# A two-layer transformer step on one core: decay rows of a chunked scan loaded step by step, and a small projection placed later

### What is the reference?

```python
def _ssd_scan(xs, dt, A, Bm, Cm, h0, return_y):
    ...
    a_cs = jnp.cumsum(jnp.moveaxis(a, 2, -1), axis=-1)
    states = jnp.einsum('bclgn,bcgrl,bclgrp->bcgrpn', Bc, decay_to_end, x)
    ...                                    # scan over chunks -> h_prev
    seg = a_cs[..., :, None] - a_cs[..., None, :]
    Lm = jnp.exp(jnp.where(lower, seg, -jnp.inf)).astype(xs.dtype)
    cb = jnp.einsum('bclgn,bcsgn->bcgls', Cc, Bc)
    y_diag = jnp.einsum('bcgls,bcgrls,bcsgrp->bclgrp', cb, Lm, x)
    y_off = jnp.einsum('bclgn,bcgrpn,bcgrl->bclgrp', Cc, ..., jnp.exp(a_cs).astype(xs.dtype))
    return (y_diag + y_off).reshape(Bsz, L, H, P), h_last
# forward and backward scan, summed with d_skip * xs; then the gated norm:
    u = (y.reshape(Bsz, L, SSD_WIDTH) * jax.nn.silu(z))
    u = u * lax.rsqrt(jnp.mean(u * u, axis=-1, keepdims=True) + NORM_EPS)
```

### What does the change do?

The rows of forward decays go into one buffer and those of backward decays into two; the exponent operation writes from there into the ER buffers. Rows of step n + 1 are asked for right after the exponents of step n, each step alone, and not for two steps at a time. The wait for ER to be free moves from the load to the exponents. Squares (ScalarE) and the gate multiply (VectorE) of a chunk follow its end by no extra step; the scratch of the squares is TY[2], so GpSimd waits for them. On VectorE and GpSimd the end of a chunk comes ahead of the step's own selection and product. And the dt projection is woven in half a step count later: its first part comes after two pieces of the projection, not ahead of the first.

```diff
-        def load_rows(act, g, n):
+        def load_rows(act, g, n, d):
...
-            if k == 0:
+            if k == 0 and d == 0:
                 act.wait_ge(*at("acD"))
+            elif k == 0:
                 act.wait_ge(*at("gam", 5, 1))
                 act.wait_ge(*at("full", ("row", 5, 1)))
-            if k > 2:
-                act.wait_ge(*at("yd", (k - 3) // 8, (k - 3) % 8 // 2, (k - 3) % 2))
-                act.wait_ge(*at("sel", (k - 3) // 8, (k - 3) % 8))
-            for d in range(2):
-                act.dma_start(r3(rows_of(k, d), 128), acsD[...].partition_broadcast(128)).then_inc(
-                    *up(S(f"rb_in{2 * (k % 3) + d}"), ("rb", g, n, d), by=16))
+            elif d == 0:
+                act.wait_ge(*now(S("act_er")))
+            elif k > 1:
+                act.wait_ge(*at("sel", (k - 2) // 8, (k - 2) % 8))
+            act.dma_start(r3(rows_of(k, d), 128), acsD[...].partition_broadcast(128)).then_inc(
+                *up(S(f"rb_in{d + d * (k % 2)}"), ("rb", g, n, d), by=16))
 
         def rows_of(k, d):
-            return (RB if d else ER)[k % 3]
+            return RB[1 + k % 2 if d else 0]
 
         def act_exponents(act, g, n):
...
+            if k > 2:
+                act.wait_ge(*at("yd", (k - 3) // 8, (k - 3) % 8 // 2, (k - 3) % 2))
             for d in range(2):
                 act.wait_ge(*at("rb", g, n, d))
...
-                    act.activation(r_[:, one_head], r_[:, one_head], ACT.Identity, bias=col, scale=1.0).then_inc(
+                    act.activation((r_ if d else ER[k % 3])[:, one_head], r_[:, one_head], ACT.Identity, bias=col, scale=1.0).then_inc(
...
+            for d in range(2):
+                load_rows(act, g, n + 1, d)
...
         def act_chunks(act, g):
-            for n in range(2):
-                load_rows(act, g, n)
+            for d in range(2):
+                load_rows(act, g, 0, d)
             for n in range(5):
...
                 if n == 4:
-                    act_two_exponents(act, g, 0)
+                    act_exponents(act, g, 0)
                 yield
             for n in range(10):
-                if n % 2 == 0 and n < 8:
-                    if n:
-                        load_rows(act, g, n + 1)
-                        act_two_exponents(act, g, n)
-                if n == 8:
-                    act_square_z(act, g, 1)
-                elif n == 6:
-                    act_square_z(act, g, 0)
+                if n < 7:
+                    act_exponents(act, g, n + 1)
                 if n < 8:
                     act_decays(act, g, n)
+                if n >= 2:
+                    act_second(act, g, n - 2)
                 yield
-            for c in (2, 3):
-                act_square_z(act, g, c)
...
-        def act_two_exponents(act, g, n):
-            act_exponents(act, g, n)
-            act_exponents(act, g, n + 1)
-            load_rows(act, g, n + 2)
-
-        def act_square_z(act, g, c):
+        def act_second(act, g, n):
+            c, hq = divmod(n, 2)
+            if hq == 0:
+                return
             act.wait_ge(*at("u", g, c))
-            if g:
-                act.wait_ge(*at("yD", 4 * g - 2))
-            if M.count.get(id(S("act_uu")), 0):
-                act.wait_ge(*now(S("act_uu")))
-            act.activation(yTb[0], zs2[g % 2][:, c, :], ACT.Square, ...
+            act.wait_ge(*at("ty3", g, c))
+            act.activation(TY[2], zs2[g % 2][:, c, :], ACT.Square, ...
...
 def dve_chunks
             for n in range(10):
+                if n >= 2:
+                    dve_second(dve, g, n - 2)
                 if n < 8:
                     dve_first(dve, g, n)
-                if n >= 5:
-                    dve_join(dve, g, n - 4)
                 if n >= 2:
-                    dve_second(dve, g, n - 2)
+                    dve_join(dve, g, n - 2)
                 yield
-            dve_join(dve, g, 7)
...
 def pool_chunks
             for n in range(10):
+                if n >= 2:
+                    pool_second(pool, g, n - 2)
                 if n < 8:
                     pool_first(pool, g, n)
-                if n >= 2:
-                    pool_second(pool, g, n - 2)
                 yield
...
 def pool_second
+            if c or g:
+                pg, pc = (g, c - 1) if c else (g - 1, 3)
+                pool.wait_ge(*at("uu", pg, pc))
             pool.wait_ge(*at("skip", g, c))
...
-            weave(take(proj, 5), pe_dt(pe), 0.5, 1.0)
+            weave(take(proj, 5), pe_dt(pe), 0.5)
```

More of the change, by code:

```diff
@@ L1189, in load_rows @@
             k = n_of(g, n)
-            if k == 0:
+            if k == 0 and d == 0:
                 act.wait_ge(*at("acD"))
+            elif k == 0:
                 act.wait_ge(*at("gam", 5, 1))
                 act.wait_ge(*at("full", ("row", 5, 1)))
-            if k > 2:
-                act.wait_ge(*at("yd", (k - 3) // 8, (k - 3) % 8 // 2, (k - 3) % 2))
-                act.wait_ge(*at("sel", (k - 3) // 8, (k - 3) % 8))
-            for d in range(2):
-                act.dma_start(r3(rows_of(k, d), 128), acsD[32 * d + h0:32 * d + h0 + 4, c * 128:(c + 1) * 128].partition_broadcast(128)).then_inc(
-                    *up(S(f"rb_in{2 * (k % 3) + d}"), ("rb", g, n, d), by=16))
+            elif d == 0:
+                act.wait_ge(*now(S("act_er")))
+            elif k > 1:
+                act.wait_ge(*at("sel", (k - 2) // 8, (k - 2) % 8))
+            act.dma_start(r3(rows_of(k, d), 128), acsD[32 * d + h0:32 * d + h0 + 4, c * 128:(c + 1) * 128].partition_broadcast(128)).then_inc(
+                *up(S(f"rb_in{d + d * (k % 2)}"), ("rb", g, n, d), by=16))
         def rows_of(k, d):
-            return (RB if d else ER)[k % 3]
+            return RB[1 + k % 2 if d else 0]
         def act_exponents(act, g, n):
@@ L1252, in act_chunks @@
                 act_z_guess(act, g)
-        def act_two_exponents(act, g, n):
-            act_exponents(act, g, n)
-            act_exponents(act, g, n + 1)
-            load_rows(act, g, n + 2)
-        def act_square_z(act, g, c):
-            act.wait_ge(*at("u", g, c))
-            if g:
-                act.wait_ge(*at("yD", 4 * g - 2))
-            if M.count.get(id(S("act_uu")), 0):
-                act.wait_ge(*now(S("act_uu")))
-            act.activation(yTb[0], zs2[g % 2][:, c, :], ACT.Square, bias=0.0, scale=1.0, accum_out=ssy[:, c:c + 1]).then_inc(
+        def act_second(act, g, n):
+            c, hq = divmod(n, 2)
+            if hq == 0:
+                return
+            act.wait_ge(*at("u", g, c))
+            act.wait_ge(*at("ty3", g, c))
+            act.activation(TY[2], zs2[g % 2][:, c, :], ACT.Square, bias=0.0, scale=1.0, accum_out=ssy[:, c:c + 1]).then_inc(
                 *up(S("act_uu"), ("uu", g, c)))
@@ L3076, in sp_program @@
             weave(sp_bc(sp), sp_ada_rest(sp), 1)
-            weave(sp_proj(sp, 0), sp_dt(sp), 0.5, 1.0)
+            weave(sp_proj(sp, 0), sp_dt(sp), 0.5)
             for g in range(3):
@@ L3132, in act_program @@
             proj = act_proj(act, 0)
-            weave(take(proj, 5), act_dt(act), 0.5, 1.0)
+            weave(take(proj, 5), act_dt(act), 0.5)
             filler = chain(proj, *[act_proj(act, g) for g in (1, 2, 3)], act_na_qk(act, 0), act_na_qk(act, 1))
@@ L3169, in dve_program @@
             proj = dve_proj(dve, 0)
-            weave(take(proj, 5), dve_dt(dve), 0.5, 1.0)
+            weave(take(proj, 5), dve_dt(dve), 0.5)
             filler = chain(proj, *[dve_proj(dve, g) for g in (1, 2, 3)], dve_na_qk(dve, 0), dve_na_qk(dve, 1, 0))
```

### What did one profiled run look like?

One profiled execution on the slowest core, in us unless ns is written; L12 is line 12 of the kernel. 1 busy time (PEld: TensorE's weight loads), 2 busy tenths in 40 slices (PEclk: granted clock), 3 DMA queues, 4 the chain that ended last, 5 costly groups with the idle time before them and its releaser, 6 DMA issues.

```text
span 3911.4 us, 33012 instructions
## 1 busy us (share of the span) xinstructions
PE 3627.2 (93%) x12600; PEld 1750.7 (45%) x12600; DVE 1151.3 (29%) x2612; ACT 767.0 (20%) x1772; POOL 428.8 (11%) x393
## 2 busy tenths in 40 slices
PE   8999999999999798788888788999999989999999
PEld 3555555444444433233332344555444545454444
DVE  3355656333201303110111034433221144432211
ACT  2135454223201200000000022222110122221100
POOL 0003324011000000000000002101220021012200
PEclk9899999999999899999999999999999999999999
DMA  8413223112224599999999961012222211122220
GB/s 282 154 61 97 87 72 103 49 56 87 65 65 178 212 409 409 409 409 409 409 409 409 409 236 54 27 44 81 85 76 74 76 54 38 38 92 77 74 81 27
DMA packets 302209, 634.08 MB, mean 162 GB/s; under 512 B 32554, under 2 KB 145818, under 8 KB 301798
## 3 DMA queue, kind: packets, MB, share of 16 engines
q1 hardware_dynamic: 241278, 592.28, 40.7%
q10 hardware_dynamic: 60776, 39.70, 3.7%
HBM read 625.50 MB, written 10.24 MB: 163 GB/s over the span
## 4 chain that ended last, share of the span: by engine, by line
PE 55%; DMA 17%; DVE 3%; SPq 1%; issue 1%; POOL 0%; ACT 0%; DVEq 0%
PE psum L308 27%; DMA arena<-in_w_exp_up_dram 7%; DMA arena<-in_w_exp_gate_dram 6%; PE psum L1638 6%; PE psum L2441 5%; PE psum L2898 4%; PE psum L2934 4%; DMA arena<-in_w_exp_down_dram 4%; PE psum L1462 2%; PE psum L2919 1%; PE psum L1490 1%; PE psum L2367 1%; PE psum L1471 1%; SPq L277 1%; PE psum L2833 1%
## 5 line engine op out<-in xcount | busy, mean ns | idle before, releaser
L308 PE MATMUL psum<-arena 128*128 128x512 f32 (+1 forms) x3200 | 1302.9, 565 | 2.6 <-POOL arena L2040 2.4
L308 PEld LDWEIGHTS psum<-arena 128*128 128x128 f32 x3200 | 609.8, 193 | 675.3 <-issue 653.0
L2441 PE MATMUL psum<-arena 128*64 128x512 f32 x3072 | 692.9, 597 | 141.7 <-DMA arena<-in_w_exp_up_dram 77.1
L2441 PEld LDWEIGHTS psum<-arena 128*64 128x64 f32 x3072 | 232.4, 136 | 583.3 <-issue 567.5
L1638 PE MATMUL psum<-arena 128*128 128x512 f32 x768 | 351.0, 612 | 0.0
L810 PE MATMUL psum<-arena 128*128 128x512 f32 (+1 forms) x768 | 255.9, 491 | 1.1 <-DVE arena L550 1.1
L1638 PEld LDWEIGHTS psum<-arena 128*128 128x128 f32 x768 | 147.0, 195 | 193.4 <-issue 192.5
L1570 DVE CUSTOM_DVE_ANT_0 arena<-psum,arena 128x512 f32<-128x512 f32 (+3 forms) x224 | 113.9, 546 | 391.2 <-PE psum L1462 391.0
L2977 POOL TENSOR_SCALAR arena<-arena 128x512 f32<-128x512 f32 x88 | 138.6, 1576 | 697.7 <-ACT arena L2956 697.7
L810 PEld LDWEIGHTS psum<-arena 128*128 128x128 f32 x768 | 144.4, 191 | 107.9 <-issue 96.1
L2983 DVE SCALAR_TENSOR_TENSOR arena<-arena 128x512 f32<-128x512 f32 x88 | 66.2, 752 | 426.5 <-POOL arena L2977 426.5
(11 more groups left out here) (276 smaller groups left out, 2909.4 us busy)
## 6 DMA issues: line engine op xcount, KB each, us to landing
arena<-in_w_exp_gate_dram SPq DMA_DIRECT2D x128, 1024.0 KB, 18.6
arena<-in_w_exp_up_dram SPq DMA_DIRECT2D x128, 1024.0 KB, 18.5
arena<-in_w_exp_down_dram SPq DMA_DIRECT2D x128, 1024.0 KB, 18.5
arena<-in_w_in_dram SPq DMA_DIRECT2D x64, 1024.0 KB, 5.2
arena<-in_w_up_dram SPq DMA_DIRECT2D x88, 512.0 KB, 4.9
arena<-in_w_ada_dram SPq DMA_DIRECT2D x24, 1024.0 KB, 9.1
arena<-in_w_down_dram SPq DMA_DIRECT2D x20, 1024.0 KB, 5.1
arena<-acs_scratch ACTq DMA_DIRECT2D x64, 256.0 KB, 4.6
```

Source lines behind the costliest of these rows:

```text
L308: mm = pe.matmul(shaped(b, l, r), l, r, start=kt == 0, stop=kt == nkt - 1)
L2441: mm = pe.matmul(banks[n][64 * j:64 * j + 64, :], lhs[:, kt, 64 * j:64 * j + 64], w, start=kt == 0, stop=kt == 2 * nkb - 1)
```

### How fast was the old version?

| | |
|---|---|
| time, median of 3 runs | 3913.21 us (3911.12 to 3913.76) |
| the profiled execution: time, span | 3913.21 us, 3911.4 us |
| busy share: TensorE, VectorE, ScalarE, GpSimd | 93%, 29%, 20%, 11% |
| TensorE busy, 300 to 600 us (most of the scan) | 94.03, 94.13, 93.56 of each 100 us |
| granted clock there | 0.97 |
| DMA share there | 0.30 to 0.32 |

### What did the forecast say?

TensorE was taken to bound the time in the scan stage. 13 us won at the last-pair waits, less 4.5 for the dt projection and 2 for group 3, gave about 7 us faster: 3906 us, range 3891 to 3920.

### Faster or slower?

The kernel now needs 0.76% more time.

The changed kernel takes 3942.66 us (median of 4 runs, 3939.9 to 3944.32) where the kernel before takes 3913.07 us: a ratio of 1.0076, 95% interval 1.0058 to 1.0093, so about 30 us slower. The profiled execution has a span of 3938.1 us.

What follows compares the result with a forecast made beforehand.

Steps and rivals of the forecast that it cites:

- added waits in the pairs with convolutions: Scan, part of the slower case: GpSimd's new order and the rows add waits there; no separate size; slower given 0.17.
- a gain of 13 us: Scan, last pair of a group: 2.8 us saved three times, and perhaps half of the slow-clock loss, about 13 us.
- The reading of the wait at the last pair: Last pair of a group: decay rows issued only after y(4) delay step 6's exponent, queued behind step 7; TensorE idles 4.36 us.
- GpSimd's wait at the last pair: Last pair of a group: skip terms added before step 7's product, operations chained, leave about 1.6 us of waiting.
- the strongest way to a slower kernel: GpSimd's order and rows keep or add waits, late dt chain costs its whole 8.5 us: about 3923 us; slower 0.17.
- The dt move, forecast as a loss of 4 to 5 us: dt projection behind two convolutions: gain of about 4 us, against 5 of waiting and 3.5 of slow clock.
- The wait of 5.75 us: dt chain on VectorE begins after the fourth convolution, covered by only one z tile (about 7 us): 5 us of waiting.
- The matmuls won more than forecast: dt projection: its 96 records, 19.75 us at the lower clock, would take 12 us behind two convolutions.
- The 64 convolution records at the start: Convolutions put ahead of the dt projection start at the low clock and give back some 3.5 us.
- The matmuls behind the new wait: After the wait for the late dt chain: 3.5 us lost to slow clock.
- The 2 us put down for the last group: Group 3 of the scan: two us more may be lost.
- the right second term: Slow clock of TensorE after a last-pair wait: 3.4 us each, about 8 us per wait in all; perhaps half saved.

### Why was the prediction wrong?

The forecast was 3906 us, 7 us faster; the change made the kernel 30 us slower (3942.66 us, ratio 1.0076).

**The main cause was not in the sum at all.** The change does the end of a chunk at once on three engines in a row: GpSimd's sums, VectorE's gate multiply, ScalarE's squares. Each of them works through its program in order, so each stands still at its link and holds what comes behind: in the scan VectorE waited 63.2 us for the sums, where it waited 20.2 before, and ScalarE 53.1 us for the gate multiply, where it did not wait for it at all before. Behind the squares stands the padding of the next convolution tile, the copy that ScalarE makes of it for VectorE. In one pair of steps it came 4.56 us after TensorE was done with the tile, and 0.04 us in the kernel before. From there VectorE's convolution, the selection, the exponential and GpSimd's product follow one after the other, until TensorE waits for the product: 12 times, 34.7 us, for 3 times and 13.4 us. Putting only the squares back (with their old scratch) won 0.49%, about 19 of the 30 us; the new chunk's end without the new rows, beside the dt move (the dt projection placed later), measured 1.0070. The prediction named added waits in the pairs with convolutions as a way to a slower kernel, through GpSimd's order and the rows, but gave them no price, and put nothing down for the squares and the gate multiply. ScalarE is busy a fifth of the time; its place in the order was what counted, not its load.

**The parts do not add up, as they use one margin.** In that pair before the change, GpSimd's products ended 4.1 us before TensorE took the second of them. In the changed kernel the second product ended 8.4 us later after the tile than before. With the squares put back it ended 4.5 us later, and TensorE waited 0.32 us for the product of that pair and not 3.59.

**The rows, forecast with GpSimd's order as a gain of 13 us, were a loss.** The reading of the wait at the last pair was right: with the rows asked for a step at a time, the dt move, and the chunk's end as before, those three waits shrank from 4.6 us to 2.06, 2.06 and 0.36. The step that failed is that nothing else was taken to pay for it. The exponents of the next step now stand between the two exponentials (decays) of a chunk, and three waits of 2.5 us came at the first chunk of a group and three of 0.59 to 2.18 at the third. Twice, 3.8 us in all, TensorE waited further on instead, at the state matmuls of the next group, behind the same end of the last chunk on VectorE. In sum this part cost about 10 us by the times (1.0011 against 0.9986 for the dt move alone, some 6 us either way) and 5.8 us by the scan of the profiled executions. That the exponents between the decays make the waits at the first chunk is read from the order in the trace; moving the decays ahead in odd steps took these away, but waits of 3.46 us at the second chunk came in their place, and nothing was won.

**GpSimd's wait at the last pair, put at 1.6 us, was 4.1 to 4.3 us.** The chain of GpSimd was sized well, but it was taken to start on time. With the squares put back these waits were 3.6 to 3.8 us, and the padding in front of them still came 1.9 to 2.1 us after the tile was done; less that, 1.5 to 1.9 us are left, an estimate from these rows. GpSimd's order, which the prediction named with the rows as the strongest way to a slower kernel, does hold the product in this wait (it began 3.0 us after its exponential had ended, at 465.93 for 462.96 us, behind the three sums), but beside the rest of the change it was a help: with the product put back ahead of the sums the kernel took 3973.85 us (ratio 1.0170), since the sums release the gate multiply, the squares and the activation behind them, for which the transposes then waited 38.5 us.

**The dt move, forecast as a loss of 4 to 5 us, was a gain of about 5** (0.9986 alone). The wait of 5.75 us was forecast well (5 us). The matmuls won more than forecast (10.83 us for 19.75, where 12 was forecast). The 64 convolution records at the start lost less to the clock: they took 21.59 us in the changed kernel and 21.20 us before, 0.4 us more where 3.5 was forecast. The matmuls behind the new wait took 2.9 us longer than before, where 3.5 was forecast. And a term was missing: in the kernel before TensorE waits 2.62 us for an activation in this stretch and is slow behind it (7.04 us of z matmuls take 8.38), and with the move this wait is gone. The 2 us put down for the last group were not lost either: from its first M matmul to its last state part it took 41.1 us for 42.2.

**The clock was the right second term, but not as a fixed price per wait.** In the scan 15.6 of the 36.3 us lost are TensorE at a lower clock (granted 0.93 for 0.96). After a wait of 3.59 us four records took 3.73 us that otherwise take 1.94, as in the kernel before; the granted clock of the 6.3 us from there is 0.50. The Trainium skill, in "TensorE: Matmul & The Clock Gate", Part 1, says that a monitor of TensorE's activity switches its clock between 1.2 and 2.4 GHz; these rows, which differ by a factor of 1.9, agree. But the number of waits does not set this loss: with the new chunk's end and without the new rows TensorE waited on M 12 times too, 29.2 us, and its busy time in the scan was only 3.9 us more than before.

### What carries over to other kernels?

When a step is moved earlier in an engine's program, ask what stands behind it in that program: an engine that is busy a fifth of the time can still hold the one that sets the end, if a late operand stops it ahead of work that others wait for. A lag of a step or two between links of a chain across engines is slack: taken out of three links at once, it left TensorE 18.5 us more idle in the scan (38.4 for 19.9) even with the rows loaded as before. When undoing an order on one link, look at all waits and not only at the one that it was meant for: here the wait for the product fell from 34.7 to 19.0 us while the ratio rose from 1.0076 to 1.0170.

### What did the runs show of the hardware?

The same 96 matmul records of 64 columns took 19.75 us behind a wait of 2.50 us and 10.83 us behind two convolution tiles. In the first case six transposes behind them still took 1.49 us (0.83 in the second), so the clock had stayed low: granted 0.53 from 166.2 to 185.9 us, where in the changed kernel it is 1.00 from 185.0 to 195.7. Convolutions started behind the same wait were at full speed almost at once: six transposes took 1.54 us, and then 64 records 21.59 us for 21.20 (granted clock 0.96 from 163.5 to 185.0 us). The move that put the 96 records behind the convolutions made the kernel 5 us faster by itself (ratio 0.9986).
